# Query, gate and output projections as small units between attention matmuls, the input norm once per block

## What was changed

The work of a sequence is ordered anew. The kv phases go through the blocks in the order 1, 2, ..., 0; each block is normed and transposed once, its transposed form is written to a DRAM scratch and read back for the query work, and the norm of the next block stands between the chunks of the current one. Only the first block of a sequence has a q phase of its own. In each attention phase stand, as "units", the output projection of the block before and the query and gate projections of the next one: at most 212 units (one matmul of 512 columns, or four of 128), spread evenly over the iterations, after the value matmuls. They use banks 6 and 7 alternately; the value sums have banks 4 and 5 alone and are copied to SBUF by VectorE at the end of each pair. Copies and squares of the query and output work go from ScalarE to VectorE; the tanh of the gate and the small Ln and Exp stay on ScalarE, a few iterations behind their unit. The out phase remains only for the last block of all.

```diff
 def phases_of(seqs):
         for b in range(nb):
             out.append(("att", base, s, b, bi + b))
-            if b + 1 < nb:
-                out.append(("q", base, s, b + 1))
-            out.append(("out", base, s, b))
...
+    out.append(("out", base - seqs[-1], seqs[-1], nb - 1, bi - 1))
+def uses_of(ph, has_out, has_q):
+    names = ["P0", "P1"] if has_q else []
+    names += ["T%d" % c for c in range(8)] if has_out else []
+    names += ["R0", "M0", "P2", "R1", "M1", "P3", "R2", "M2"] if has_q else []
+    names += ["O0"] if has_out else []
+    names += ["R3", "M3"] if has_q else []
+    names += ["O1", "O2"] if has_out else []
+    names += ["P4", "P5", "R4", "P6", "R5", "P7", "R6"] if has_q else []
+    names += ["O3"] if has_out else []
+    names += ["R7"] if has_q else []
+    names += ["O4", "O5", "O6", "O7"] if has_out else []
+    names += ["G%d" % j for j in range(8)] if has_q else []
...
+        if ph == "att":
+            bank = 6 + u % 2
...
+        uses.append(Use(k, j, 8 if k in "POG" else 1, bank))
 # TensorE, attention
             for m in range(steps):
                 if m + 2 < steps:
                     qk(m + 2)
+                if kb == 0:
+                    for u, k in units[m]:
+                        side(u, k, r0)
+                    if pr:
+                        e.wait_ge(d_fin, pr)
...
+                if kb:
+                    for u, k in units[m]:
+                        side(u, k, r0)
 # TensorE, one unit
+        def side(u, k, r0):
+            if k == 0:
+                take(u.bank)          # wait until the bank's last use was read
+            if u.kind == "P":
+                ins = e.matmul(bk(u.bank), lhsT=wbf[n % NWB][:, k, :], rhs=hT[:, k, :], ...)
...
+            else:
+                ins = e.matmul(bk(u.bank), lhsT=mixT[:, k, tt * 128:(tt + 1) * 128],
+                               rhs=wout[:, k, half * 512:(half + 1) * 512], ...)
 # VectorE, end of a pair
+            e.wait_ge(pe_pv, it)
+            e.tensor_copy(out=o_sb[:], in_=o_two).then_inc(d_fin, 1)
 # VectorE, a query chunk of group A
+                e.tensor_copy(out=t_a[i][:], in_=bk(bank)).then_inc(d_read, 1)
+                e.wait_ge(d_read, r)
+                e.tensor_tensor(out=t_sq[sq % 2][:], in0=t_a[i][:], in1=t_a[i][:], op=ALU.mult)
...
+                e.tensor_scalar(out=t_qg[i][:], in0=t_a[i][:], scalar1=vecs[:, V_GQ:V_GQ + 1], ...)
```

More of the change, by code:

```diff
@@ L30 @@
 CH_GA = 18
-CH_GB = 22
 N_CH = 26
@@ L36 @@
 V_GQ, V_GK, V_SUB = 8, 9, 10
-NXB = 4
+NXB = 3
 NWB = 4
 NE = 3
+NSTG = 8
+KV_KINDS = "abbbbvvvvv"
 def phases_of(seqs):
     out = []
-    base = 0
+    base = bi = 0
     for s in seqs:
         nb = s // QB
+        for b in list(range(1, nb)) + [0]:
+            out.append(("kv", base, s, b, bi + b))
+        out.append(("q", base, s, 0, bi))
         for b in range(nb):
[L48 to L51, removed]
-            if b + 1 < nb:
-                out.append(("q", base, s, b + 1))
-            out.append(("out", base, s, b))
+            out.append(("att", base, s, b, bi + b))
@@ L55, in phases_of @@
         base += s
-    return out
[L59 to L74, removed]
+        bi += nb
+    out.append(("out", base - seqs[-1], seqs[-1], nb - 1, bi - 1))
@@ L77, in halves_of, with __init__ @@
+    return out
+PAIRS = [(t, i) for i in range(4) for t in (1, 2)]
 def halves_of(typ):
     return [("A", 0), ("B", 1)] if typ == 1 else [("B", 0), ("A", 1)]
[L81 to L101, removed]
+class Use:
+    def __init__(self, kind, j, units, bank):
+        self.kind, self.j, self.units, self.bank = kind, j, units, bank
+        self.done = 0
@@ new lines, in spread, with side_work @@
+def spread(uses, steps):
+    units = [[] for _ in range(steps)]
+    total = sum(u.units for u in uses)
+    s = 0
+    for u in uses:
+        for k in range(u.units):
+            m = s * steps // total
+            units[m].append((u, k))
+            u.done = m
+            s += 1
+    return units
+def side_work(ph):
+    kind, _base, s, b, bi = ph
+    nb = s // QB
+    uses = uses_of(kind, kind == "out" or (kind == "att" and bi > 0), kind == "q" or (kind == "att" and b + 1 < nb))
+    if kind == "att":
+        n = 8 * (s // 128)
+        return uses, spread(uses, n), n
+    units = [[(u, k) for k in range(u.units)] for u in uses]
+    for m, u in enumerate(uses):
+        u.done = m
+    return uses, units, len(uses)
@@ new lines, in o_a, with hb_of, next_kv @@
+    def o_a(tt):
+        return o_sb[:, tt // 2, 260 + (tt % 2) * 66:260 + (tt % 2) * 66 + 64]
+    phases = phases_of(SEQS)
+    row0 = {}
+    for ph in phases:
+        row0[ph[4]] = ph[1] + ph[3] * QB
+    first_bi = {}
+    for ph in phases:
+        first_bi[ph[1]] = min(first_bi.get(ph[1], ph[4]), ph[4])
+    def hb_of(ph):
+        nb = ph[2] // QB
+        return (nb - 1 - (ph[3] - 1) % nb) % 2
+    def next_kv(ip):
+        return ip + 1 < len(phases) and phases[ip + 1][0] == "kv" and phases[ip + 1][1] == phases[ip][1]
@@ L236, in _ @@
             else:
                 np_ += 1
[L238 to L255, removed]
@@ L257, in _ @@
-        n = rp = 0
-        first = True
-        load_x_group()
-        for ph in phases:
[L261 to L283, removed]
@@ L284, in _, with weights @@
-        for i in range(NXB):
-            e.wait_ge(y_st[i], 16 * sum(1 for j, k in enumerate(xt_kind) if k == "o" and x_use(j)[0] == i))
+                e.wait_ge(p_wch, np_)
+            e.dma_start(out=stage(ch).rearrange("p (a b) -> p a b", a=8), in_=wch[ch]).then_inc(s_ld[ch % NSTG], 16)
+        n = r = it = kv = 0
+        hs = [0, 0]
+        stored = 0
+        def weights(ch):
+            nonlocal n, stored
+            if n < NWB:
+                e.wait_ge(w_st[n], 16 * len(range(n, N_CH, NWB)))
+            else:
+                e.wait_ge(pe_proj, n - NWB + 1)
+            if n == 0:
+                for i in range(1, NWB):
+                    e.wait_ge(w_st[i], 16 * len(range(i, N_CH, NWB)))
+            e.dma_start(out=wbf[n % NWB][:], in_=wsc[ch]).then_inc(w_ld[n % NWB], 16)
+            n += 1
@@ new lines, in _ @@
+        for ph in phases:
+            kind, base, s, b, bi = ph
+            t0 = b * QB
+            if kind == "kv":
+                if r:
+                    e.wait_ge(d_tb, r)
+                    e.wait_ge(d_read, r)
+                if it:
+                    e.wait_ge(pe_qk, it)
+                e.dma_start(out=rope_all(first_bi[base]),
+                            in_=rope_d[:, :, t0:t0 + QB].rearrange("f p t -> p f t")).then_inc(rd_ld, 16)
+                for j in range(10):
+                    weights(j)
+                    if j == 3 and b:
+                        e.wait_ge(d_hT, 4 * (kv + 1))
+                        e.dma_start(out=hsc[bi], in_=hbuf[hb_of(ph)][:]).then_inc(h_st[hb_of(ph)], 16)
+                        hs[hb_of(ph)] += 1
+                kv += 1
+                r += 5
+            elif kind == "q":
+                for j in range(16):
+                    weights(10 + j)
+                r += 8
+            elif kind == "att":
+                if t0 + QB < s:
+                    e.wait_ge(pe_proj, n)
+                    for i in range(2):
+                        if hs[i]:
+                            e.wait_ge(h_st[i], 16 * hs[i])
+                    e.dma_start(out=hT[:], in_=hsc[bi + 1]).then_inc(h_ld, 16)
+                    e.wait_ge(d_tb, r)
+                    e.wait_ge(d_read, r)
+                    e.dma_start(out=ropeF[:], in_=rope_d[0:2, :, t0 + QB:t0 + 2 * QB].rearrange(
+                        "f p t -> p f t")).then_inc(rf_ld, 16)
+                    for j in range(16):
+                        weights(10 + j)
+                        if j == 6:
+                            e.wait_ge(d_tb, r + 4)
+                            e.wait_ge(d_read, r + 4)
+                            e.dma_start(out=ropeF[:], in_=rope_d[2:4, :, t0 + QB:t0 + 2 * QB].rearrange(
+                                "f p t -> p f t")).then_inc(rf_ld, 16)
+                    r += 8
+                it += 8 * (s // 128)
@@ L306, in _, with store @@
+        n_scaled = y = 0
+        n_stored = [0] * NXB
+        def store(i):
+            nonlocal y
             y += 1
             e.wait_ge(d_y, y)
-            e.dma_start(out=ys[row:row + 128, :], in_=xbuf[slot][:]).then_inc(y_st[slot], 16)
+            e.dma_start(out=ys[xt_rows[i]:xt_rows[i] + 128, :], in_=xbuf[i % NXB][:]).then_inc(y_st[i % NXB], 16)
+            n_stored[i % NXB] += 1
+        for i in range(len(xt_rows)):
+            if i < NXB:
+                e.wait_ge(d_lam, 1)
+            elif xt_kind[i - NXB] == "n":
+                n_scaled += 1
+                e.wait_ge(d_scale, n_scaled)
+            else:
+                store(i - NXB)
+                e.wait_ge(y_st[i % NXB], 16 * n_stored[i % NXB])
```

(218 more changed lines are left out.)

845 lines of the change are left out of this document (388 added, 457 removed).

## What the kernel has to compute

```python
def mixer_layer(x, ...):                       # D_MODEL 1024, HEAD_DIM 64, one layer
    h = rmsnorm(x, g_norm)
    proj = h @ w_in                            # 1024 -> 3328 columns
    qa, ka, va, ga, qb, kb, vb, gb = split(proj)
    qa, ka = rmsnorm per head; axial rotary    # group A: 8 query heads, 2 key/value heads
    oa = softmax(qa ka^T / 8) va * silu(ga)
    qb, kb = rotary(qb), rotary(kb)            # group B: 4 heads with two softmax maps each
    ob = (softmax(qb1 kb1^T / 8) - lam * softmax(qb2 kb2^T / 8)) vb
    ob = rmsnorm(ob) * (1 - lam_init) * silu(gb)
    return x + concat(oa, ob) @ w_out
y = rmsnorm(mixer_layer(x), g_final)
```

## Baseline

| | us |
|---|---|
| median of 2 runs | 4799.28 (4751.79 to 4846.78) |
| the profiled execution, time | 4747.3 |
| the profiled execution, span of the slowest core | 4745.8 |
| PE busy / weight loads / VectorE / ScalarE | 3904.1 / 2349.1 / 1478.0 / 3629.4 |
| mean granted TensorE clock | 0.933 |

### One profiled run, no edit

The page is one execution under the profiler, slowest core; times in us unless marked ns, Lnnn a source line. Parts: engine busy times, 40 slices in busy tenths (PEclk is TensorE's granted clock), DMA queues, the critical chain, the costliest instruction groups (busy, mean ns, idle before and its releaser), DMA issues.

```text
span 4745.8 us, 100306 instructions; the slowest of 8 cores (4733.1 to 4745.8 us)
## 1 busy us (share of the span) xinstructions
PE 3904.1 (82%) x41888; PEld 2349.1 (49%) x41888; DVE 1478.0 (31%) x2986; ACT 3629.4 (76%) x4722; POOL 73.6 (2%) x81
## 2 busy tenths in 40 slices
PE   0788888877888888677898988988989889889897
PEld 0555544544545545354554555555545455455454
DVE  3534243335342442455214113131141131311412
ACT  0476968754869678544896996979969879699697
POOL 3000000000000000000000000000000000000000
PEclk9889989987989999787998999999989999999899
DMA  8621130135121311355102002011030020110200
GB/s 258 175 78 46 54 99 28 54 88 181 44 68 32 99 46 37 125 172 169 43 2 73 27 5 96 2 46 54 1 99 1 21 79 2 46 54 1 81 1 19
DMA packets 123327, 308.93 MB, mean 65 GB/s; under 512 B 12416, under 2 KB 12544, under 8 KB 122880
## 3 DMA queue, kind: packets, MB, share of 16 engines
q1 hardware_dynamic: 109920, 262.13, 18.7%
q0 software_dynamic: 9216, 33.56, 1.8%
q10 hardware_dynamic: 3744, 6.82, 0.4%
HBM read 262.09 MB, written 40.37 MB: 64 GB/s over the span
## 4 chain that ended last, share of the span: by engine, by line
ACT 62%; PE 23%; DVE 7%; issue 4%; DMA 3%; POOL 0%; DVEq 0%; ACTq 0%; SPq 0%; POOLq 0%
ACT E L577 58%; PE ps L366 8%; PE ps L371 6%; PE ps L455 5%; ACT hbf L485 2%; PE ps L345 1%; DVE t_b L702 1%; DVE hT L678 1%; DMA wsc<-wbf 1%; DVE hbf L670 1%; DMA wbf<-wsc 1%; PE ps L397 1%; DVE t_a L706 1%; DVE qT L710 1%; PE ps L419 1%
## 5 line engine op out<-in xcount | busy, mean ns | idle before, releaser
L577 ACT ACTIVATE E<-ps 128x1024 bf16<-128x1024 f32 x3072 | 2827.9, 1229 | 18.0 <-PE ps L400 17.5
L397 PE MATMUL ps<-qT,kaT 64*128 64x512 bf16 x3072 | 1199.3, 391 | 180.0 <-ACT E L577 58.2
L400 PE MATMUL ps<-qT,kbT 64*128 64x512 bf16 x3072 | 1199.4, 391 | 113.3
L419 PE MATMUL ps<-VB,E 128*128 128x129 bf16 x12288 | 1244.6, 225 | 7.5 <-ACT E L577 6.3
L419 PEld LDWEIGHTS ps<-VB,E 128*128 128x128 bf16 x12288 | 706.8, 98 | 714.2 <-issue 680.0
L425 PE MATMUL ps<-VA,E 128*128 128x65 bf16 x12288 | 882.0, 194 | 0.0
L769 DVE RECIPROCAL rcp<-ps 128x4 f32<-128x4 f32 x128 | 23.4, 183 | 2304.5 <-PE ps L425 2304.5
L425 PEld LDWEIGHTS ps<-VA,E 128*128 128x128 bf16 x12288 | 671.0, 98 | 0.0
L371 PE MATMUL ps<-hT,wbf 128*128 128x512 bf16 x1664 | 463.7, 433 | 60.3 <-DVE hT L678 49.3
L397 PEld LDWEIGHTS ps<-qT,kaT 64*128 64x128 bf16 x3072 | 283.1, 92 | 367.9 <-ACT E L577 326.5
L345 PE MATMUL ps<-cmat_bf,hbf 128*128 128x128 bf16 x1024 | 124.0, 297 | 389.0 <-DVE hbf L670 389.0
(11 more groups left out here) (70 smaller groups left out, 2274.7 us busy)
## 6 DMA issues: line engine op xcount, KB each, us to landing
wbf<-wsc SPq DMA_DIRECT2D x416, 256.0 KB, 2.7
xbuf<-xs SPq DMA_DIRECT2D x192, 512.0 KB, 4.8
ropeb<-rope SPq DMA_DIRECT2D x32, 1024.0 KB, 6.7
ys<-xbuf POOLq DMA_DIRECT2D x64, 512.0 KB, 6.3
xbuf<-wch SPq DMA_DIRECT2D x26, 512.0 KB, 7.4
wsc<-wbf ACTq DMA_DIRECT2D x26, 256.0 KB, 7.9
xbuf<-wout SPq DMA_DIRECT2D x8, 512.0 KB, 6.9
gfin_sb<-gfin SPq DMA_DIRECT2D x1, 512.0 KB, 6.0
```

Source lines behind the costliest of these rows:

```text
L397: ins = e.matmul(bk(bb), lhsT=kaT[p0:p0 + 64, ks], rhs=qT[p0:p0 + 64, i, :], start=True, stop=True)
L400: ins = e.matmul(bk(bb), lhsT=kbT[p0:p0 + 64, i, ks], rhs=qT[p0:p0 + 64, 4 + i, :], start=True, stop=True)
L419: ins = e.matmul(ps[:, cB:cB + 129], lhsT=E[:, uB * 512 + tt * 128:uB * 512 + (tt + 1) * 128], rhs=VB[:, kb, i, 0:129], start=first and tt ...
L577: e.activation(out=Eb[it % NE][:], in_=bk(b0, 2), func=AF.Exp, scale=0.125)._wait_ge(pe_qk, it + 1).then_inc(a_exp, 1)
```

## Forecast, written ahead of the run

ScalarE was taken to bound attention, and no engine to be full in the gaps between. 4750 - 1140 removed + 370 added = 3980 us, and a shorter start might give 80: 3900 us, range 3740 to 4080.

## Timing with the edit

The edit saved 7.3% of the run time.

The kernel after the change takes 4411.3 us, median of 11 runs, for 4750.5 us before, median of 10. The ratio is 0.927 (95% interval 0.924 to 0.931), so 7% faster. In some executions one die runs at a lower clock and takes longer; the ratios leave most of these out, the medians do not. The profiled execution took 4407.1 us with a span of 4405.5 (before: 4747.3 and 4745.8). The prediction was 3900, range 3740 to 4080.

A forecast was written before the change was run, and what follows sets the result against it.

The forecast's parts named there:

- The bound in attention: In attention: ScalarE bounds, a score matmul starting every 0.92 us, while TensorE's last weight load ends 0.72 us in.
- 13 gaps of about 70 us: Between two attentions, where no engine is full: 13 gaps of about 70 us are removed, about 910 us.
- The failed step, first: Inside attention: added work costs 370 us, 160 in long blocks and some 210 over eight blocks with the lighter short ones.
- A full long block: Long sequence's attention: units make TensorE 0.90 us per iteration, just under ScalarE's pace; ScalarE work and stalls add about 20 us.
- The failed step, second: Outside attention: key/value and query phases save about 170 us, two out phases of about 30 us go, the start may give 80.
- the start: Start of the program: a shorter start of weights and hidden first norms may give 80 us back.
- A key/value phase: Key/value phases with hidden norm: from about 34 to 23 us, 13 times; with shorter q phases about 170 us.
- The rival that was named: Dense PE work in attention at half clock, over 1.45 us per iteration with units: about 5000 us in all; slower, chance 0.02.

The follow-up runs named there:

- the closing in parts: Against the kernel after the change, VectorE's work at the end of a head pair is split, the rest following in three parts behind the next three iterations' answers: 4321 us, ratio 0.908.

## Review

### Why the prediction was wrong

Main cause of the outcome: the query, gate and output projections hidden in the attention of the long sequence, where TensorE has slack beside ScalarE, made the kernel 7% faster. Its seven full blocks (those that carry output, query and gate units) with the gaps behind them went from 312 to 276 us each, 250 of the 340 us gained; with the same units placed behind the attention such a block took 320 us and the kernel 4883 (4857 in the profiled execution), slower than before the change. The gain stayed at 340 us for the 850 forecast, for these reasons.

- The bound in attention was read rightly: ScalarE at 0.92 us per iteration, TensorE with slack. That 13 gaps of about 70 us would go was nearly right: a gap of 75 us between exponentials became one of 6 to 7 us, 890 us in all for the 910 said. What stayed has two waits that end almost together, the load of the next block's input and a small Ln that waits for VectorE behind the last pair; moving only the first away, in a kernel where VectorE's work at the end of a head pair was already cut into parts, left the boundary at 6.5.
- The failed step, first: what the units add inside attention was put at 370 us: a full short block was to take 150 us, and each long one about 20 more than before. It is about 610. A full short block grew from 120 to 184 us. Its parts, from the timeline after: 128 iterations at 0.78 us and 212 units at 0.21 are 144 us (the prediction had 138); TensorE idles 24 us, some 16 of them for answers of VectorE and 8 for exponentials, some of them queued behind ScalarE's small work; and a mean clock of 0.90 costs, at an estimate, 0.10 of 184, 18 us. Together 186. The prediction had 12 us for the waits and nothing for the clock. For 17 us of it VectorE's order is shown as the cause: with VectorE's work at the end of a head pair cut into parts, not a single operation removed, a short block fell from 191 to 174 us with its boundary, idle TensorE from 24 to 17 us, and the clock rose to 0.96. With blank units as well, places without a matmul ahead of the uses of a bank that was used just before, it fell to 169 us, clock 0.98. Leaving out half of every projection's sum then took 11 us more, of 20 us of matmuls, so volume is a part of what is left; the rest was not separated.
- A full long block grew by 33 us for 20. Iteration and units are 256 x 0.78 + 212 x 0.21 = 244 us, not the 0.90 x 256 = 230 that I worked out from the last weight load, which ends 0.72 us into an iteration: the score matmul of the next one does not start there but 0.06 us later. ScalarE, busy 254.5 of 270.6 us, is nearly full: cutting VectorE's work at the end of a pair into parts changed nothing here, blank units took 3 us off and halving the sums 7 more. By the trace the 33 us are about 13 us of ScalarE's added work (tanh, Ln, Exp, table loads), about 8 us of exponentials that no longer follow each other closely (254 of them were busy 241 us, 0.95 each for 0.92), and short mutual waits; no run parts the three.
- The failed step, second: outside attention 310 us were to go, in key/value and query phases, out phases and the start; it was 61, namely 2 at the start, 21 between the short sequences and 51 ahead of the long one, less 13 by which the time behind the last exponential grew. A key/value phase fell from 33.4 to 29.8 us in the long sequence and to 32 in a short one, not to 23, a figure that no row gave: TensorE alone is busy 24.4 of the 29.8 us, and waits another 5 for VectorE. Hiding the norm does pay: undoing it alone cost about 105 us. But the phase left bare takes 37.9 us, so more than half of what hiding brings makes good a phase that had grown. The query phase of its own, 50 us with its norm before, takes 48.5 us without one. VectorE took over ScalarE's copies and squares there and is busy 33 us, for 23 behind the norm before; that this is why was not tested. And the first exponential came at 287 us for 289: the start gave 2 us and not 80.
- The rival that was named, half clock throughout with 5000 us, did not come. But it was the right engine state at the wrong scale: in a full short block of 184 us each of the seven stretches at 1.2 GHz follows a wait of TensorE of 1.9 us or more, none dense work, and together they are a fifth of its time.

The Trainium skill, "TensorE: Matmul & The Clock Gate", section "HAM oscillation — how this bites in real kernels", describes this for waits on DMA: an engine that waits between bursts of matmuls is put back to half rate and begins the next burst cold, which is paid at every such wait. The trace agrees, with a wait for VectorE: behind 3.29 us of it an iteration took 1.74 us for 0.99. The Trainium skill, "ScalarE: Activation LUTs", section "Table sets: the hidden batching unit", puts tanh with exp in one set and ln with exp in another. The trace agrees: of 59 table loads of 1283 ns (33 before) 58 stand at a tanh or an Ln and none at an attention exponential. With tanh and Ln both between the exponentials, three loads stand inside each full long block, 3.8 us on the engine that is nearly full there, where before nearly all stood in the gaps.

What was not tried: the query phase and the start alone, and the copy of the value sums alone. With the units behind the attention, where this copy stays, attention was 4 to 5 us longer per block (124 for 120, 242 for 237), which is all that the runs say of it.

### What to carry to other kernels

Before hiding work in a loop, take the free time of each engine from one iteration measured from start to start, and compare it with the work per iteration: here TensorE had 0.92 less 0.78 us free per iteration, some 36 us in a block with 256 iterations and 18 in one with 128, for 45 us of units; the first became 36 us shorter with its gap, the second 4. With two banks for the hidden work the latency of the answers counts, so look at what stands ahead of them in the answering engine's order; cutting one piece of VectorE work of 5 us into parts was worth 90 us here. And count a wait of the matrix engine twice, once for itself and once for the slow stretch behind it: here a wait of 3.29 us had some 6 us at half clock behind it.

### What the runs showed of the hardware that was not expected

- After a wait of 3.29 us TensorE ran at the lower of its two levels for about 6 us: one iteration 1.74 us for 0.99. Shorter waits have it too: in the same short block TensorE was busy 0.73 of 3 us, in a wait of 2.27 us, and then ran at a mean of 0.52 (columns: stretch, its us, PE busy, granted clock, DMA share, GB/s). Two waits of 1.85 us were followed by such a stretch as well, one of 1.88 us in the kernel with the closing in parts was not.

```profile
1368.00:1371.00 3.00, 0.73 (x10) 1.00 0.26 80
1371.00:1374.00 3.00, 3.00 (x28) 0.52 0.00 0
```

- An iteration of attention on TensorE alone takes 0.78 us from start to start, though its last weight load ends at 0.72.
- An exponential of 128x1024 takes about 0.92 us in an unbroken row (nine in 8.35 us) and 1.02 us when it stands alone, so each short break costs ScalarE a tenth of a microsecond beside the wait. Both from the kernel before:

```profile
4476.48 1.02 ACT L577 ACTIVATE E<-ps 128x1024 bf16<-128x1024 f32 x1 [0.18 <-PE ps L400]
...
4541.43 8.35 ACT L577 ACTIVATE E<-ps 128x1024 bf16<-128x1024 f32 x9
```
